# Two-layer banded/latent attention trunk on 8 cores: a new order of work from a wider time estimate, and latent projections moved between PSUM bank rings

**Profile.** One profiled execution on the slowest core, in us unless ns is written; L12 is line 12 of the kernel. 1 busy time (PEld: TensorE's weight loads), 2 busy tenths in 40 slices (PEclk: granted clock), 3 DMA queues, 4 the chain that ended last, 5 costly groups with the idle time before them and its releaser, 6 DMA issues.

```text
span 2100.6 us, 36939 instructions; the slowest of 8 cores (2088.4 to 2100.6 us)
## 1 busy us (share of the span) xinstructions
PE 1944.6 (93%) x14532; PEld 1046.9 (50%) x14532; DVE 1259.0 (60%) x2725; ACT 1232.1 (59%) x2333; POOL 168.6 (8%) x416
## 2 busy tenths in 40 slices
PE   5789999998999999998989989999898999999996
PEld 2345455554555455444434455555445555545453
DVE  4666645456665544666657656564665645267878
ACT  2457485855748576665634465666546556666564
POOL 5000000000000000000020000000000000000000
PEclk9999999999999999999999999999999999999998
DMA  9522212022211284597532111110211207256422
GB/s 186 140 67 74 66 46 75 32 68 72 69 54 41 67 208 128 135 216 199 167 107 76 61 34 58 44 59 24 70 60 37 66 16 184 90 164 181 149 92 116
DMA packets 84790, 199.43 MB, mean 95 GB/s; under 512 B 9750, under 2 KB 26890, under 8 KB 82058
## 3 DMA queue, kind: packets, MB, share of 16 engines
q1 hardware_dynamic: 75050, 167.19, 25.6%
q0 software_dynamic: 9568, 29.89, 8.3%
HBM read 172.27 MB, written 52.03 MB: 107 GB/s over the span
## 4 chain that ended last, share of the span: by engine, by line
PE 69%; DVE 12%; ACT 10%; DMA 4%; issue 3%; SPq 1%; POOL 1%; POOLq 0%; DVEq 0%
PE psa L101 68%; ACT sb_pt L108 6%; ACT sb_sc L108 2%; DVE sb_pt L112 2%; DVE sb_sg L120 1%; PE psa L104 1%; DVE sb_sc L112 1%; DMA rows<-sb_rwo 1%; DVE sb_pt L120 1%; DVE sb_ona L112 1%; DVE sb_hb L120 1%; DVE sb_mx L120 1%; DMA sb_va<-x 1%; ACT sb_sq L108 1%; SPq L136 1%
## 5 line engine op out<-in xcount | busy, mean ns | idle before, releaser
L108 ACT ACTIVATE sb_pt<-psa 128x512 bf16<-128x512 f32 (+2 forms) x1248 | 612.1, 552 | 148.2 <-PE psa L101 139.6
L101 PE MATMUL psa<-sb_hb,sb_w 128*128 128x512 bf16 x2560 | 614.8, 382 | 29.0 <-DVE sb_sg L120 23.9
L101 PEld LDWEIGHTS psa<-sb_hb,sb_w 128*128 128x128 bf16 x2560 | 242.4, 98 | 305.8 <-DVE sb_sg L120 34.1
L101 PE MATMUL psa<-sb_qb,sb_ckt 128*128 128x512 bf16 (+3 forms) x1280 | 340.5, 351 | 15.2 <-ACT sb_pt L108 9.9
L112 DVE TENSOR_TENSOR sb_pt<-sb_pt,sb_eb 128x256 bf16<-128x256 bf16 (+2 forms) x608 | 178.9, 297 | 265.8 <-ACT sb_pt L108 257.8
L101 PE MATMUL psa<-sb_qa,sb_ka 128*128 128x256 bf16 (+3 forms) x896 | 217.8, 305 | 9.9 <-ACT sb_pt L108 6.0
L101 PE MATMUL psa<-sb_ckvt,sb_pt 128*128 128x129 bf16 x2176 | 224.8, 221 | 0.6 <-POOL sb_pt L129 0.6
L101 PEld LDWEIGHTS psa<-sb_ckvt,sb_pt 128*128 128x128 bf16 x2176 | 169.4, 98 | 100.2 <-issue 2.4
L101 PE MATMUL psa<-sb_w,sb_hb 128*128 128x512 bf16 x896 | 214.1, 385 | 2.4 <-ACT sb_va L108 1.0
L101 PE MATMUL psa<-sb_va,sb_pt 128*128 128x65 bf16 x2240 | 168.9, 195 | 39.1 <-DVE sb_ona L112 29.9
L101 PEld LDWEIGHTS psa<-sb_va,sb_pt 128*128 128x128 bf16 x2240 | 136.5, 99 | 125.3 <-DVE sb_pt L112 43.4
(11 more groups left out here) (162 smaller groups left out, 2598.4 us busy)
## 6 DMA issues: line engine op xcount, KB each, us to landing
sb_xs<-x SPq DMA_DIRECT2D x72, 256.0 KB, 3.5
mixd<-sb_mx SPq DMA_DIRECT2D x128, 128.0 KB, 1.9
sb_xs<-h SPq DMA_DIRECT2D x56, 256.0 KB, 4.3
sb_w<-w_in POOLq DMA_DIRECT2D x24, 512.0 KB, 16.8
sb_rb<-rows SPq DMA_DIRECT2D x38, 256.0 KB, 3.8
sb_w<-h SPq DMA_DIRECT2D x16, 512.0 KB, 10.8
y<-sb_w SPq DMA_DIRECT2D x16, 512.0 KB, 3.6
sb_cs<-ropes SPq DMA_DIRECT2D x30, 256.0 KB
```

What stands on the lines that cost most here:

```text
L101: return self.place(lambda h: h.matmul(out, lhsT=lhsT, rhs=rhs, start=start, stop=stop, skip_group_check=skip))
L108: return self.place(lambda h: h.activation(out=out, in_=in_, func=func, scale=scale))
```

**Timings so far.**

| | value |
|---|---|
| time, median of 3 runs | 2109.76 us (2106.16 to 2158.4) |
| profiled execution | 2102.11 us |
| span of its slowest core | 2100.6 us (cores 2088.4 to 2100.6) |
| TensorE busy in the span | 1944.6 us, 93% |
| VectorE busy | 1259.0 us, 60% |
| ScalarE busy | 1232.1 us, 59% |
| mean granted TensorE clock | 0.984 to 0.987 |

**Computes.**

```python
def reference(x, p, positions, norm_mix, w_in, rel_bias, g_q, w_uq, g_kv, w_ukv, w_out,
              norm_ple, w_pe, w_pg, b_pg, norm_final):
    cos, sin = rope_tables(positions, B_ROPE)
    h = x                                                          # (16, 2048, 1024) f32
    for i in range(DEPTH):                                         # 2 layers
        xn = rmsnorm(h, norm_mix[i])
        z = xn @ w_in[i]                                           # (B, S, 3008)
        q_a, k_a, v_a, gate_a, c_q, c_kv, k_rope_raw, gate_b = split_cols(z, IN_SIZES)
        # A: 8 heads of 64, each 64-frame chunk sees itself and the 8 chunks before, learned bias
        o_a = chunked_relpos_attention(q_a.reshape(shp), k_a.reshape(shp), v_a.reshape(shp), rel_bias[i])
        # B: 4 heads, latent attention: q from rmsnorm(c_q) @ w_uq, rotated part, block-causal
        o_b = mla_attention(c_q, c_kv, k_rope_raw, g_q[i], w_uq[i], g_kv[i], w_ukv[i], cos, sin)
        mixed = jnp.concatenate([o_a * jax.nn.silu(gate_a), o_b * jax.nn.silu(gate_b)], axis=-1)
        h = h + mixed @ w_out[i]
        gate = jax.nn.sigmoid(rmsnorm(h, norm_ple[i]) @ w_pg[i] + b_pg[i])
        h = h + (p[i] @ w_pe[i]) * gate
    return rmsnorm(h, norm_final)
```

**Modification.** It has four parts.

1. `Pace` keeps an estimate of the two round banks, of ScalarE and of VectorE beside that of the score banks; a projection step that finds its round bank taken lets an attention step go first if that one is ready no later.
2. VectorE's mask multiply of a banded unit that is scored just ahead of the last `values` of a head is issued behind the emptying of that head's accumulator, not ahead of it.
3. `lq` (latent queries), `lr` (rotated queries), `ltr` and `xsum` take banks 0 and 1 (`ROUND_BANKS`) and no longer one of banks 2, 3, 7.
4. In slabs with t > 1 two latent units, not one, stand behind each banded head's last unit, and the extra one in odd heads is gone (24 latent units among the banded ones, before 20); the load of x for slab 2 of the first layer is issued at the end of slab 0.

```diff
--- before.py
+++ after.py
@@ -165,9 +165,10 @@
     for hh in range(8):
         for j in range(nt):
             out.append(("a", hh, j, j == nt - 1))
-            if j in (1, nt - 1) or (hh % 2 == 1 and j == 3 < nt - 1):
-                out += ub[:1]
-                ub = ub[1:]
+            if j in (1, nt - 1):
+                some = 2 if j == nt - 1 and t > 1 else 1
+                out += ub[:some]
+                ub = ub[some:]
     return out + ub
 
 
@@ -175,15 +176,12 @@
 UNITS = [units_of(n) for n in range(NG)]
 
 
-
-RING_USE = {"lq": 1, "lr": 2, "ltr": 1, "xsum": 1}
...
+        self.unmasked = []
         self.out = []
 
+    def on_act(self, after, us):
+        self.act = max(self.act, after + self.LAG) + us
+        return self.act + 0.1
+
+    def on_dve(self, after, us):
+        self.dve = max(self.dve, after + self.LAG) + us
+        return self.dve + 0.1
+
+    def next_round(self):
+        return self.round[self.round_turn % len(self.round)]
+
+    def take_round(self, free):
+        self.round[self.round_turn % len(self.round)] = free
+        self.round_turn += 1
+
+    def take_ring(self, free):
+        self.ring[self.turn % len(self.ring)] = free
+        self.turn += 1
+
+    def when_other(self, group):
+
+        s = group[2][0] if group[2] else ("",)
+        if (s[0] == "z" and s[4] != 1) or s[0] in ("lsum", "lrow", "xrow", "absorb", "out", "lq", "lr", "ltr", "xsum"):
+            return self.next_round()
+        return 0.0
+
     def spend(self, pe, act, steps):
-        self.pe += pe
-        if act:
-            self.act = max(self.act, self.pe + 0.25) + act
         for s in steps:
-            for _ in range(RING_USE.get(s[0], 0)):
-                self.ring[self.turn % len(SCORE_BANKS)] = self.pe + 1.0
-                self.turn += 1
+            kind = s[0]
+            if kind == "z":
+                _, l, _, tile, part = s
+                if part != 1:
+                    self.pe = max(self.pe, self.next_round())
+                self.pe += 1.73 if part == 2 else 0.865
+                if part == 2:
+                    self.take_round(self.on_act(self.pe, 0.6))
+                elif part == 1:
+                    if T_CQ <= tile < T_CKV:
+                        self.take_round(self.on_act(self.pe, 0.6))
+                        if l == 0:
+                            self.on_act(self.act, 0.6)
+                        else:
+                            self.on_dve(self.act, 0.7)
...
+            elif kind in ("lsum", "xrow", "lrow", "absorb", "out"):
+                self.pe = max(self.pe, self.next_round()) + {"lsum": 0.35, "absorb": 0.25, "out": 1.73}.get(kind, 0.15)
+                us = {"lsum": 0.3, "absorb": 0.7, "out": 0.7}.get(kind)
+                self.take_round(self.on_dve(self.pe, us) if us else self.on_act(self.pe, 0.3))
+            elif kind in ("lq", "ltr", "xsum"):
+                self.pe = max(self.pe, self.next_round()) + {"lq": 0.43, "ltr": 0.3, "xsum": 0.4}[kind]
+                if kind == "ltr" or (kind == "lq" and s[3] % 2 == 0):
+                    self.take_round(self.on_act(self.pe, 0.6))
+                else:
+                    self.take_round(self.on_dve(self.pe, 0.7 if kind == "lq" else 0.2))
+            elif kind == "lr":
+                for _ in range(2):
+                    self.pe = max(self.pe, self.next_round()) + 0.43
+                    self.take_round(self.on_dve(self.pe, 0.7))
+                self.on_dve(self.dve, 1.2)
...
     def when(self, s):
 
         if s[0] == "values":
             kind, _, j, _ = UNITS[s[2]][s[3]]
-            return max(self.ready[s[1:]], self.emptied[kind == "b"] if j == 0 else 0.0)
-        bank = self.ring[self.turn % len(SCORE_BANKS)]
+            return max(self.ready.get(s[1:], 0.0), self.emptied[kind == "b"] if j == 0 else 0.0)
+        bank = self.ring[self.turn % len(self.ring)]
         return bank if s[0] == "scores" else max(bank, self.done[s])
+
+    def mask(self, unit, after):
+        self.ready[unit] = self.on_dve(after, 0.3 if UNITS[unit[1]][unit[2]][2] < 4 else 0.42)
 
     def attend(self, s):
...
-            self.act = max(self.act, self.pe + 0.22) + 0.066 + 0.000833 * (SL - lo)
-            self.ring[bank] = self.act + 0.15
+            free = self.on_act(self.pe, 0.066 + 0.000833 * (SL - lo))
+            self.take_ring(free)
+            ahead = len(SCORE_BANKS)
             if kind == "a":
-                self.dve = max(self.dve, self.act + 0.14) + (0.35 if j < 4 else 0.4)
-                self.ready[s[1:]] = self.dve + 0.06
+                if k >= ahead and UNITS[n][k - ahead][3]:
+                    self.unmasked.append((s[1:], free))
+                else:
+                    self.mask(s[1:], self.act)
             else:
-                self.ready[s[1:]] = self.act + (0.45 if j >= 4 * t else 0.15)
+                self.ready[s[1:]] = self.act + (0.45 if j >= 4 * t else 0.1)
         elif s[0] == "values":
...
+            if last or (kind == "b" and j == 4 * t + 1):
+                free = self.on_dve(self.pe, 0.66)
+                if last:
+                    self.emptied[kind == "b"] = free
+                    if kind == "a":
+                        self.done["atail", l, n, hh // 2] = free
+                    else:
+                        self.done["btail", l, n, hh] = free
+            for unit, after in self.unmasked:
+                self.mask(unit, after)
+            self.unmasked = []
+        elif s[0] == "btail":
             self.pe += 0.23
-            if s[0] == "btail":
-                self.act = max(self.act, self.pe + 0.2) + 0.5
-                self.ring[bank] = self.done[("bmix",) + s[1:]] = self.act + 0.2
-            else:
-                self.dve = max(self.dve, self.pe + 0.2) + 0.6
-                self.ring[bank] = self.dve + 0.2
+            free = self.on_act(self.pe, 0.55)
+            self.take_ring(free)
+            self.done[("bmix",) + s[1:]] = free
         else:
-            self.pe += 0.22
-            self.dve = max(self.dve, self.pe + 0.2) + 0.6
-            self.ring[bank] = self.dve + 0.2
+            self.pe += 0.23
+            self.take_ring(self.on_dve(self.pe, 0.7))
 
     def fill(self, attention, other, last=True):
 
         i = j = 0
         while i < len(attention) or (last and j < len(other)):
-            if i < len(attention) and (j == len(other) or self.when(attention[i]) <= self.pe + self.SLACK):
+            if i == len(attention):
+                goes = False
+            elif j == len(other):
+                goes = True
+            else:
+                a, o = self.when(attention[i]), self.when_other(other[j])
+                goes = a <= self.pe + self.SLACK or (o > self.pe + self.SLACK and a <= o)
+            if goes:
                 self.attend(attention[i])
                 i += 1
             else:
@@ -354,7 +436,7 @@
                 steps[end - 32 + k][2].append(("rope", 1, k) if k < 11 else ("sin", 1))
             steps[end - 19][2].append(("bload", 0, 0))
             steps[end - 8][2].extend([("bias", 0, 0), ("bload", 0, 1)])
-            steps[end - 1][2].extend([("bias", 0, 1), ("ropeout", 0), ("tables", 0, 1), ("ropeout", 1)])
+            steps[end - 1][2].extend([("bias", 0, 1), ("xload", 0, 2), ("ropeout", 0), ("tables", 0, 1), ("ropeout", 1)])
         for i, (pe, act, s) in put.items():
             steps[i] = (steps[i][0] + pe, steps[i][1] + act, steps[i][2] + [s])
     return steps[:cut], steps[cut:]
@@ -442,7 +524,8 @@
         for n in range(1, NG):
             ta, tb = attention_steps(l, n - 1)
             one, two = project_steps(l, n)
-            steps.append(("xload", l, n + 1) if n + 1 < NG else ("w2", l, 0))
+            if (l, n) != (0, 1):
+                steps.append(("xload", l, n + 1) if n + 1 < NG else ("w2", l, 0))
             pace = Pace()
             pace.fill(tb, pace.fill(ta, one, False) + two)
             steps += pace.out
@@ -481,13 +564,13 @@
         if kind == "z" and s[4] in (0, 2):
             wide = False
             take(("z",) + s[1:4], 0, ROUND_BANKS)
-        elif kind in ("lsum", "absorb"):
+        elif kind in ("lsum", "absorb", "lq", "ltr", "xsum"):
             take(s, 0, ROUND_BANKS)
-        elif kind in ("scores", "atail", "btail", "bmix", "lq", "ltr", "xsum"):
+        elif kind in ("scores", "atail", "btail", "bmix"):
             take(s, 3, SCORE_BANKS)
         elif kind == "lr":
-            take(s + (0,), 3, SCORE_BANKS)
-            take(s + (1,), 3, SCORE_BANKS)
+            take(s + (0,), 0, ROUND_BANKS)
+            take(s + (1,), 0, ROUND_BANKS)
         elif kind in ("xrow", "lrow"):
             take(s + (0,), 0, ROUND_BANKS)
             if s[:3] == ("lrow", 0, 0):
@@ -1220,8 +1303,25 @@
                 dv.wait_ge(*C.at("aproj", l, n, "tanh", tile))
                 dv.stt(out, scf(f), 1.0, PS[bank], ALU.add, ALU.mult).then_inc(*C.up("dproj", l, n, tile))
 
+            def mask(l, n, k):
```

(96 more changed lines are left out.)

**After the run.** Faster: a run takes 0.59% less time than it did.

The changed kernel takes 2097.67 us (median of 6 runs) against 2109.14 us of the kernel before, taken beside it; the ratio of the two is 0.9941, 95% interval [0.9923, 0.9959]. That is about 12 us less, a small gain that is clear of the noise. The profiled execution's slowest core is core 1 with a span of 2094.0 us.

What follows compares the result with a forecast made beforehand. TensorE was taken to bound the kernel where the change acts. Gains of 23 + 9 + 3 less costs of 6 and 7 gave 22 us, so 2088 us, 8 in 10 between 2068 and 2107.

Steps and rivals of the forecast that it cites:

- TensorE bounds these stretches, and what changes is its waits: Interleaved slabs: TensorE busy 190.4 and 185.3 of 200 us; no matmul removed, only waits can shrink, 5 to 7 per cent left.
- Head waits: 38 us become 15, a gain of 23: Next banded head's values wait for the accumulator's emptying; reordered masks and a second latent unit take off about 60 per cent.
- Gate waits: a gain of 9: Projection tiles wait for a round bank behind gate evictions, 26.5 us; the new estimate halves 18 of them in interleaved slabs.
- An undisturbed score ring (banks 2, 3, 7 without the latent steps) gives 3: Score banks, with latent steps moved to the round banks: a gain of perhaps 3 us.
- Two round banks cost 6 us in the first slabs and 7 us in the interleaved ones: Latent and rotated queries in projection banks: near 3 us a layer in slab 0, about 7 us of new waits in interleaved slabs.
- The other side: Round banks limit each slab's second half: 14 slabs lose 3 us each behind VectorE, no head waits won, near 2140 us.

**Why the prediction's total held and a term of it failed.**

The prediction was a gain of 22 us, to 2088 us, and the kernel took 2097.67 us, 12 us less than before. The time lies in the range of 2068 to 2107 us, but by luck in part: the gains were put at 35 us and came to about 57, the cost of the bank move was put at 13 us and came to 45, and the two errors offset each other.

**The main cause of the outcome** is that three parts of the change (the estimate, the place of the masks, the latent units with the earlier load of x) win about 57 us and the fourth, the move to the two round banks, gives 45 of them back. With the latent queries, rotated queries, latent transpose and row sums put back into the score banks, and every step in the same order, the kernel takes 0.973 of the kernel before (2050.61 against 2106.5 us). The bank move put alone into the kernel before makes it 1.0215. By the ratios (0.9941 against 0.973, 1.0215 against 1) both differences are 45 us.

**TensorE bounds these stretches, and what changes is its waits.** Right. The number of matmuls is the same, and each part's gain or loss shows in the waits. The waits alone don't give the time, though: 79 new waits of 0.4 us are 32 us, and the kernel lost 45. At one such wait of 0.35 us, read in the trace, the stop also left 0.18 us more that the profile counts as busy.

**Head waits: 38 us become 15, a gain of 23.** Right in mechanism, too small in size. On the slowest core the waits for the scaled output and the reciprocal fell from 38.0 to 6.2 us, and 6.8 us of waits for masks (1.3 us before, mean of the cores) take a part back. Both causes that were named are shown. With the masks behind the emptying, and nothing else, the kernel took 0.9901 of the time and these waits fell from 40.1 to 22.5 us (mean of the cores, transposes included); with two latent units behind a head, and nothing else, it took 0.9873 and they fell to 27.8 us.

**Gate waits: a gain of 9.** Right, again too small: they fell from 26.6 to 12.0 us. The new estimate alone brings them to 16.6 us and the time to 0.9924. The prediction gave this gain to the estimate only; two latent units behind a head, alone, also lower these waits to 19.3 us.

**An undisturbed score ring (banks 2, 3, 7 without the latent steps) gives 3.** Not found. With the bank move alone the waits behind the exponentials went from 16.4 to 17.4 us. They do fall in the changed kernel, to 9.0 us, but stay at 9.0 when the latent steps go back into the score ring, so other parts did that. The new estimate alone brings them to 10.6 us, the latent units alone to 11.7 us, and a single wait of 5.87 us in them goes with the earlier load of x. **That load was in no term of the sum**: before the change ScalarE stood 6.15 us for x of slab 2 at about 100 us, with TensorE behind it, and neither wait is there after it.

**Two round banks cost 6 us in the first slabs and 7 us in the interleaved ones.** This is the step that failed: 13 us were forecast and 45 measured, and nearly all of the gap is in the interleaved slabs. With the bank move alone slab 0 of the first layer took 3.2 us more (4.2 on the mean of four cores), near the 3 us a layer that were forecast, and the 14 interleaved slabs some 41 us more, where 7 were. The prediction took slab 0 of a layer as the place with nothing to fill in. But the latent queries come behind the value tiles in each slab's list, and by then the attention of the slab before has run out: around 335 us the trace shows projection matmuls alone, before and after the change. So all 16 slabs pay: four waits each on the copy of a key tile (three in the very first), and one on the copy of a query tile. Three of the four release a latent or rotated query and one the key tile behind the latent transpose; the prediction named rotated queries alone. The rows to read were there ahead of time: in the trace of the kernel before there is no score or value matmul from about 329 to 356 us. The unit of cost was near (one VectorE eviction of 0.7 us, less the matmuls in between, leaves 0.35 to 0.56 us), the number of places was not. And what the stops add to TensorE's busy time, 13 to 15 us with the bank move against without it, was in no term. The 19 idle us of 140 that the prediction put to slab 0 are those of 60 to 200 us, and the attention that fills the next slab starts at 89 us.

**The other side.** The strongest way to a slower kernel was put as the round banks becoming the limit of each slab's second half, 3 us in each of 14 slabs, in queues behind VectorE. The size is what happened, 2.9 us in each of the 14, though the queue is the smaller part: at the copy that was read VectorE had stood idle for 1.40 us. What kept the kernel faster is that the waits at heads and gates were won too.

What stays open: the earlier load of x was not tried by itself. In the one slab where nothing else differs, the kernel with the masks and the estimate takes 6.6 us less once the load and the latent units are added, which puts the load's share at about 6 or 7 of the 19 us that the two bring; it is read from a few profiled cores. Which of the four kinds of step costs what was read from the trace, not tried apart.

**What to carry to other kernels.**

A short step in a ring of few banks can cost more than it takes: here a bank held its tile until an eviction of 0.7 us was done, and a step of 0.43 us of matmuls ahead of its reuse left TensorE stopped for 0.35 us, though VectorE was idle. Before work moves from one ring to another, look in the trace at what else is ready at that very place, not at the stage's average. A total that comes out may hide this, so when a change has several parts, time one with each part put back: here the kernel with the bank move undone takes 0.973 of the kernel before, and the whole change 0.9941.

**What the runs showed of the hardware.**

A wait of TensorE cost more than its idle row. Where one wait of 0.35 us splits four matmuls of 512 columns into two pairs, the pairs take 1.39 us from start to start and not 0.86: 0.18 us more than the wait. Summed up, TensorE's busy time went up by 13.0 us on the slowest core with the bank move alone, for the same 14532 matmuls at a mean granted clock that differed little (0.984 in both). So a sum over the list of waits understates what the removal of waits is worth. With the bank move alone 34.6 us of waits stand for 45 us, about a quarter less; with the masks moved alone 15.6 us of waits for 21 us, with the latent units alone 16 us for 27. The whole change is the exception: it trades long waits for short ones, its waits fell by 15.1 us and its time by 12.

One late load stopped two engines: ScalarE stood 6.15 us for x of slab 2, whose square came ahead of the next exponential in its order, and TensorE stood 5.87 us for that exponential.
